# A later start for the second layer's weight loads, and softmax gathers placed inside the gate products

## What was changed

In SyncE's program the first load of the second layer waits, besides the last sum of the last head, for product P3.1 of that head; it waited for P5.1 alone. The constants of the core, which stood behind the third load, go out just before the first. In TensorE's program the transposes of the gathers g = 0 to 3 stood between zp0 and zp1 and those of g = 4 to 7 between zp1 and v2p0; they stand inside: 0 and 1 in zp0 behind k = 5 and 7, 2 to 5 in zp1 behind k = 1, 3, 5 and 7, 6 and 7 in v2p0 behind k = 1 and 3. ScalarE's tanh of the two gate products and VectorE's gating move back by one to two turns of their loops.

```diff
@@ -256,6 +256,7 @@
 
 
 PLACES = 10
+BEGIN = "P3.1"
 EARLY = {4: 5, 2: 0, 0: 8, 1: 9, 5: 3, 6: 1, 3: 6, 8: 7, 7: 4, 9: 2}
 FIRST_FREE = {5: "P5.1", 0: "P7.1", 8: "P4.1", 9: "P4.1", 3: "P4.1", 1: "P3.1", 2: "out13"}
 
@@ -726,13 +727,14 @@
                 else:
                     if u == LOADS[0]:
                         sp.wait_ge(w_sum, SUMS.nth("T4", END))
+
+                        sp.wait_ge(pj_full, FULL.nth(BEGIN, END))
+                        sp.wait_ge(at_full, c("at_full", NL + 3))
+                        sp.dma_start(own_cst[:, :], core_consts).then_inc(own_in, 16)
                     if u == USED[9]:
                         halves_in()
                     sp.wait_ge(pj_full, FULL.nth(FIRST_FREE[PLACE[u]], END))
                 sp.dma_start(ring[PLACE[u]], w_second[u]).then_inc(w_in[PLACE[u]], 16)
-                if u == LOADS[2]:
-                    sp.wait_ge(at_full, c("at_full", NL + 3))
-                    sp.dma_start(own_cst[:, :], core_consts).then_inc(own_in, 16)
             sp.wait_ge(hr_lo, NB)
             for half in range(2):
                 sp.dma_start(fnorm[half * OWN:(half + 1) * OWN, :], final_norm[512 * half:512 * (half + 1)].rearrange(
@@ -1172,9 +1174,10 @@
             for b in range(NB):
                 nc.scalar.activation(hR[0][:, b, :], big[:, b, :], ACT.Copy).then_inc(hr_hi, 1)
             values1(3)
-            tanh2(0)
             for g in range(8):
-                if g == 3:
+                if g == 1:
+                    tanh2(0)
+                if g == 5:
                     tanh2(1)
                 exp2(g)
             for g in range(4):
@@ -1838,9 +1841,9 @@
             dve.wait_ge(own_in, 16)
             nc.vector.memset(eps, EPS).then_inc(root, 1)
             for g in range(10):
-                if g == 1:
+                if g == 2:
                     gate_of(0)
-                if g == 4:
+                if g == 6:
                     gate_of(1)
                 if g < 8:
                     biased(g)
@@ -2430,8 +2433,6 @@
             scores1(1)
             class_by_parts("v1u2", 6)
             class_by_parts("v1u3", 7)
-            own_product("zp0", U_Z, h_own)
-
             pe.wait_ge(t_fa, T_USES.freed("s2"))
             pe.wait_ge(t_fd, T_USES.freed("s1b"))
 
@@ -2454,12 +2455,17 @@
                     nc.tensor.transpose(o[:, k * P:(k + 1) * P], sc[:, g, k * P:(k + 1) * P], ident)
                 nc.tensor.matmul(o[rows, 3 * P:4 * P], sc[:, g, 3 * P:3 * P + OWN], ident, start=True, stop=True).then_inc(t_full, 1)
 
-            for g in range(4):
-                gathered(g)
-            own_product("zp1", U_Z + 2, h_own)
-            for g in range(4, 8):
-                gathered(g)
-            own_product("v2p0", U_V2, h_cls)
+            def gathers(first, at):
+
+                def beside(k):
+                    if k in at:
+                        gathered(first + at.index(k))
+
+                return beside
+
+            own_product("zp0", U_Z, h_own, gathers(0, (5, 7)))
+            own_product("zp1", U_Z + 2, h_own, gathers(2, (1, 3, 5, 7)))
+            own_product("v2p0", U_V2, h_cls, gathers(6, (1, 3)))
             for g in range(8):
                 weights_turned(g)
 
```

## The program it belongs to

```python
h = rmsnorm(x, b_norm[j])
proj = h @ w_in                                   # queries of three groups, and the gate z
kv = rmsnorm(x, kv_norm) @ w_kv                   # keys and values of three groups
...
s = jnp.einsum('bqhd,bkhd->bhqk', q, k) * (Dh ** -0.5)   # per group, plus a bias by distance, masked
m = jnp.max(s, axis=-1, keepdims=True)
p = jnp.exp(s - m)
o = jnp.einsum('bhqk,bkhd->bqhd', p, v) / jnp.sum(p, axis=-1, keepdims=True)
wts = jax.nn.softmax(jnp.stack(lses, axis=0), axis=0)    # over the three groups
o = jnp.sum(wts[..., None] * jnp.stack(outs, axis=0), axis=0)
o = o.reshape(B, S, D_INNER) * jax.nn.silu(z)
x = x + o @ w_out
```

## The kernel as it stood

| | |
|---|---|
| time, median of 2 runs | 664.53 us (664.05 to 665.01) |
| the profiled execution: its time, its span | 665.33 us, 663.5 us |
| spans of the eight cores | 659.3 to 663.5 us |
| granted TensorE clock, mean by core | 0.993 to 0.998 |
| TensorE busy (matmul) | 645.5 us, 97% |
| VectorE busy | 424.0 us, 64% |
| ScalarE busy | 282.5 us, 43% |
| DMA | 126.60 MB, mean 191 GB/s |

### Its profile

How to read it: one execution, slowest core, us unless ns; L and a number is a source line. 1 busy time by engine, 2 the same in 40 slices (tenths; PEclk the granted TensorE clock), 3 DMA queues, 4 the chain that set the end, 5 groups by cost and what they waited for, 6 DMA issues and landing times.

```text
span 663.5 us, 8931 instructions; the slowest of 8 cores (659.3 to 663.5 us)
## 1 busy us (share of the span) xinstructions
PE 645.5 (97%) x3542; PEld 475.2 (72%) x3542; DVE 424.0 (64%) x744; ACT 282.5 (43%) x472; POOL 4.9 (1%) x14
## 2 busy tenths in 40 slices
PE   5999999999999999999999899999999999999996
PEld 4778888888888888888888674455556587357971
DVE  4765767799986899878998925311126684781211
ACT  5345544355443364442645426433237475252200
POOL 0000000000000000000000002000000000000000
PEclk9979999999999999999999999999999999999999
DMA  8643111005430017110128999699987999998880
GB/s 255 237 142 113 64 64 63 1 0 193 140 112 1 1 63 254 64 63 1 44 84 282 335 352 346 234 305 342 343 310 252 338 329 347 341 341 297 276 286 16
DMA packets 12779, 126.60 MB, mean 191 GB/s; under 512 B 1697, under 2 KB 1953, under 8 KB 3138
## 3 DMA queue, kind: packets, MB, share of 16 engines
q1 hardware_dynamic: 12482, 125.77, 55.6%
q0 software_dynamic: 256, 0.26, 0.1%
HBM read 125.50 MB, written 0.26 MB: 190 GB/s over the span
## 4 chain that ended last, share of the span: by engine, by line
PE 94%; DVE 3%; ACT 1%; DMA 1%; issue 0%; SPq 0%; ACTq 0%; DVEq 0%
PE PJ L1927 51%; PE PJ L2286 13%; PE AT L1927 10%; PE AT L2053 3%; PE PJ L2341 2%; PE PJ L2504 2%; PE PJ L2518 2%; PE PJ L2349 1%; PE AT L2089 1%; PE AT L2299 1%; DMA cst<-in_consts 1%; PE AT L2147 1%; DVE hT_lo L1285 1%; DVE arena L1277 1%; PE AT L2040 1%; PE AT L2056 1%
## 5 line engine op out<-in xcount | busy, mean ns | idle before, releaser
L1927 PE MATMUL PJ<-arena_r,arena_w 128*128 128x512 f32 x432 | 134.5, 396 | 0.0
L1927 PEld LDWEIGHTS PJ<-arena_r,arena_w 128*128 128x128 f32 x432 | 81.1, 188 | 19.2
L773 ACT ACTIVATE arena_r<-wstore 128x1024 fp32r<-128x1024 f32 x64 | 64.0, 1051 | 34.0 <-PE PJ L1927 34.0
L1218 DVE TENSOR_TENSOR wstore_r<-wstore,arena_r 128x1024 fp32r<-128x1024 f32 x64 | 75.5, 1218 | 3.5 <-ACT arena_r L773 3.5
L1927 PE MATMUL PJ<-wstore_r,arena_w 128*128 128x512 f32 x192 | 75.8, 395 | 0.0
L1927 PE MATMUL PJ<-arena_r,hT_hi 128*128 128x512 f32 x160 | 60.3, 401 | 0.0
L1927 PE MATMUL PJ<-arena_r,hT_lo 128*128 128x512 f32 x136 | 53.3, 392 | 0.0
L1927 PE MATMUL PJ<-hT_hi,arena_r 128*128 128x512 f32 x128 | 47.7, 408 | 0.0
L1927 PE MATMUL PJ<-hT_lo,arena_r 128*128 128x512 f32 x128 | 47.1, 404 | 0.0
L1927 PE MATMUL PJ<-wstore_r,hT_hi 128*128 128x512 f32 x112 | 43.7, 390 | 0.0
L1927 PEld LDWEIGHTS PJ<-wstore_r,arena_w 128*128 128x128 f32 x192 | 36.1, 188 | 7.8
(11 more groups left out here) (273 smaller groups left out, 1168.3 us busy)
## 6 DMA issues: line engine op xcount, KB each, us to landing
arena<-in_w_second SPq DMA_DIRECT2D x19, 2048.0 KB, 15.6
wstore<-in_w_second SPq DMA_DIRECT2D x17, 2048.0 KB, 14.1
wstore<-in_w_first SPq DMA_DIRECT2D x20, 1024.0 KB, 5.8
h_store<-in_w_second SPq DMA_DIRECT2D x4, 2048.0 KB, 19.3
wstore<-in_w_qk SPq DMA_DIRECT2D x4, 1024.0 KB, 5.8
arena_f<-in_w_first SPq DMA_DIRECT2D x4, 1024.0 KB, 5.2
arena_f<-in_w_second SPq DMA_DIRECT2D x4, 1024.0 KB, 19.6
x<-in_x SPq DMA_DIRECT2D x4, 512.0 KB, 7.2
```

The lines of the kernel that those rows point to most:

```text
L773: nc.scalar.activation(half_of(high[n % 2], m), half_of(raw[home], m), ACT.Copy).then_inc(hi_done, 1)
L1218: nc.vector.tensor_tensor(half_of(dst, m), half_of(src, m), half_of(high[n % 2], m).bitcast(FP), ALU.subtract).then_inc(lo_done, 1)
L1927: ins = nc.tensor.matmul(out_ap, stat_[a], mov[b], start=start and i == 0, stop=stop and i == 2)
```

## Forecast, written ahead of the run

The prediction took TensorE to bound the kernel (645.5 us busy of 663.5), with one DMA queue nearly full in the second layer. It summed 664.5 + 3.5 + 0 = 668 us and predicted 667.8 us, range 664.0 to 671.5.

## On the chip

Run time went up by 1.8%.

The change made the kernel slower: the ratio of its times to those of the kernel before is 1.0179, with a 95% interval of 1.0156 to 1.0202, about 12 us of 665. In some runs of either kernel one die ran at a lower granted clock, and the ratio leaves these out; the eleven runs of the changed kernel spread from 675.48 to 765.2 us with them. The profiled execution took 677.68 us, with a span of 675.9 us on core 2.

A forecast was written before the change was run, and what follows sets the result against it.

The forecast's parts named there:

- the one wait: In q0p1, fifth step: second half of unit 3 lands at about 419 us, wanted at 415.4; new wait of 3.5 us.
- The other units: Second layer's remaining loads: wanted later than they land, the lag taken up by queue gaps near 415 to 427 and 500 us.
- The gathers: 30 transposes moved from between the gate products into them: same cost inside, 0, between -0.5 and +0.5 us.
- the queue carried 355 GB/s: Other-side case, queue behind 365 us: half lands at 416 us, wait under 1 us, time 664 us; no chance of its own.

## Looking back

### Why the prediction was wrong

The prediction was 667.8 us, 3.3 us more than before, with a range to 671.5; the kernel lost 12 us. The direction and the place of the loss were right. What failed is the length of the one wait, the slow clock behind it, which had no term, and the statement that the rest of the queue had room.

The main cause of the measured outcome: the second layer's weight loads start 17 us later, and the queue that brings them has no 17 us to spare. TensorE stands idle 7.93 us (on the slowest core) in q0p1, the second product of the own queries, for the second half of unit 3, one of its two blocks of 2 MB of weights, and behind this wait its clock is at 1.2 GHz, so that twelve matmul rows take 5.39 us instead of 2.74. With the later start alone, the gathers left where they were, the ratio was 1.0169 of the whole 1.0179.

Step by step:

- The prediction had the second half of unit 3 land at 419 us, wanted at 415.4: a wait of 3.5 us. Right unit, wait mis-sized: 7.93 us on the slowest core, 3.2 to 8.0 over the eight. 3.24 and 3.69 us, what was forecast, is what the two cores had whose queues began first, so its nearness to the forecast is not the slowest core's case. On every core the half is wanted 50.1 us after the first issue; it landed after 53.3 us at best and 58.1 at worst. Three things were left out. The time is that of the slowest of eight cores, and the mean rate of one was taken. On the slowest, the first bytes came at 368 us and not at 367. And a sum in strict order does not give the landing: from 368.3 to 423.9 us this core's queue moved 3.5 + 6.7 + 8.3 = 18.5 MB (303, 335 and 346 GB/s over the three stretches to 380, 400 and 423.9 us), 1.0 MB more than the 17.5 that stand up to and with the half, 3 us of it. The Trainium skill, "DMA: Bandwidth & Descriptors" (section "Why a DMA increments its semaphore by 16 and not by 1"), says that a load is split over up to 16 engines that finish independently, and that only the last of them completes it. Of the 1.0 MB, 0.3 came over other queues, GpSimd's above all; the other 0.7 MB agree with that sentence, as what faster engines have by then moved of later loads. What single engines moved is not shown.
- The clock was no term of the sum. Behind the wait the granted clock was 0.50 to 0.52, and the twelve rows cost 5.39 - 2.74 = 2.65 us more on the slowest core. Even a wait of the length that was forecast could bring this: on one core TensorE idled 3.24 us and the twelve rows took 2.79 us, on another 3.69 us and they took 5.34. With filler matmuls in place of the idle time, the rows behind took 2.80 us.
- The other units, it said, are wanted later than they land, and the gaps of the queue take up what lags. Wrong, though it hardly showed in the changed kernel itself. With unit 3's halves loaded ahead of units 5 and 6 and the start as late as in the changed kernel, the wait in q0p1 was gone, but ScalarE then waited 8.82 and 2.12 us for units 22 and 23 (parts of the keys, on the slowest core), and the ratio was still 1.0136. In the kernel before it already waited 0.29 and 0.79 us for them, in the same trace that the prediction was read from. Up to these units the queue of the kernel before has gaps of some 7 us near 420 us and some 5 near 500, and these 12 us are its slack; the later start is a debt of 17 us, and what exceeds the slack is paid at whichever unit is caught first. In the changed kernel the stop at unit 3 puts off everything behind it by 11 us, so the queue catches up and has a gap near 500 us again (some 3 us on one core). With unit 3 ahead and 4.2 MB less to load behind it, the ratio was 1.0021. The balance does not close to the microsecond: 17 less 12 is 5, and with unit 3 ahead units 22 and 23 came 8 us later than before on the slowest core; ScalarE's wait for unit 22 was 3.6 to 10.3 us over the eight.
- The gathers were to cost the same inside the products: 0, between -0.5 and +0.5 us. Missed: with them alone the ratio was 1.0014, 0.9 us. No new wait, as said, but each return from the transposes to a product with 64 stationary columns costs 0.15 us, and there are six more.
- The time was to stay as before if the queue carried 355 GB/s. Not met: 333 GB/s on the slowest core, from its first bytes to the landing.

3.5 us forecast, 4.4 more of wait, 2.7 of clock and 0.9 of gathers make 11.5 of the 12 us.

### What to carry to other kernels

A transfer queue that is nearly full is a debt account: add up its gaps between the start and the tightest unit, and a delay longer than that will be paid, wherever; moving one unit forward only moves the payment. Look for that unit among the waits of under a microsecond for a DMA in the kernel before: here they marked the unit at which nothing was left. And when a wait of several microseconds appears on TensorE, price the slow matmuls behind it too, and take the wait of the slowest core, not of the one in hand.

### What the runs showed of the hardware that was not expected

- TensorE's granted clock behind a wait: 1.00 to 0.50 with 7.93 us idle. With 3.24 us on one core the rows kept their rate (2.79 us for twelve), with 3.69 us on another they did not (5.34 us). With unit 3 ahead two cores differ in the same way further on: 3.57 us idle, and sixteen rows took 3.60 us; 3.73 us idle, and four transposes took 1.11 us in place of 0.66 and the four rows behind them 1.98 in place of 1.08.
- Eight cores that begin the same loads within 5 us of each other do not get the same: 53.3 us from issue to landing on the first, 58.0 on one of the last and 58.1 on one in the middle, for the same 17.5 MB.
- Two matmuls of 64 stationary columns each, the two of one step of a product, take 0.86 us together, as if they went side by side. One with 128 stationary columns and the same 512 moving columns took 0.87 us.
- Each return from transposes with 128 stationary columns to the 64-column product cost 0.15 us: sequences of 8, 16, 24 and 32 rows took 1.87, 3.58, 5.30 and 7.02 us.
